# Hybrid attention, recurrence and expert block on one core: router products inside the output projection, slot tables by one-hot products, 20 weight slots, a scatter that adds

## The diff under test

The rows x1 are no longer normalised before they are used. Gains are folded into the router weights and into the transposed rows, and the factor 1/rms of a token goes into the logits and, by a table, into the expert's activation. The transposes and router products of panel b run during panel b+1; those of the last panel come behind it. The slot table (row, 1/rms and gate for each slot) is made on chip by products of one-hot matrices in place of indirect writes to DRAM. x1 is stored twice as half rows of 1,024 values: one copy is what the gather reads, the other (sum_rows) is the destination to which each tile's scatter adds its gated results. The expert weights have 20 slots: two sets of eight for gate and up, and four for down; 12 chunks of expert 0 and eight of expert 1 are issued before any expert is computed, the first of them during wo2. At the end the sums are read and normalised.

```diff
         mT = at(U, KD, T)
...
         x1 = at(YATT, NT, D)
...
-        e_ring = [mem[:, RING + s * E_CHUNK:RING + (s + 1) * E_CHUNK] for s in range(2)] + \
-            [streamed[:, s * E_CHUNK:(s + 1) * E_CHUNK] for s in range(E_CHUNKS - 2)]
...
-        yfin = [at(a, 2, D) for a in (RING, U, U + 2 * D, U + 4 * D)]
...
+        MOE = U + 12288
+        xg, xgT = at(MOE, HALF), at(MOE + HALF, 8, 2, R)
+        yb = at(MOE + 2 * HALF, HALF)
...
+        yfin = [at(U + t * D, D) for t in range(NT)]
...
+        u_slots = [slot_in_mem(U + i * E_CHUNK) for i in range(4)]
+        high_slots = [slot_in_parts(HIGH + i * E_CHUNK) for i in range(4)]
+        low_slots = [slot_in_parts(LOW + i * E_CHUNK) for i in range(4)]
+        split_slots = [slot_in_parts(W_PARTS + i * E_CHUNK) for i in range(2)]
+        ring_slots = [slot_in_mem(RING + i * E_CHUNK) for i in range(2)]
+        x1_slots = [slot_in_mem(YATT + i * E_CHUNK) for i in range(4)]
+        in_slots = [u_slots + [high_slots[0], low_slots[0], high_slots[1], low_slots[1]],
+                    ring_slots + split_slots + x1_slots]
+        down_slots = [high_slots[2], low_slots[2], high_slots[3], low_slots[3]]
...
+            def load_in(expert, q, b):
+                rows = q * E_CK * P
+                for c, w in ((2 * q, w_gate), (2 * q + 1, w_up)):
+                    src = w[bass.ds(expert, 1), rows:rows + E_CK * P, :].rearrange("e (p k) n -> p (e k n)", p=P)
+                    sp.dma_start(in_slots[b][c], src).then_inc(in_loaded[b][c], 16)
+            def load_down(expert, c):
+                src = w_down[bass.ds(expert, 1), :, :].rearrange("e (p k) n -> p k (e n)", p=P)[:, c, :]
+                sp.dma_start(down_slots[c], src).then_inc(down_loaded[c], 16)
             for name, (start, chunks, _) in PANEL.items():
...
                 for g in range(chunks):
+                    if name == "wo2" and g in (2, 6):
+                        sp.wait_ge(merged_ready, 16)
+                        load_in(0, g // 4, 0)
                     load(start + g, width, w[g * CK * P:(g + 1) * CK * P, c0:c0 + width])
...
-            def expert_weights(tile, expert):
...
-                for c in range(E_CHUNKS):
...
-                        for r, v in ROOM[c]:
...
-                        sp.wait_ge(e_done, tile * E_STEPS + (step + 1 - E_STEPS))
...
-                    sp.dma_start(e_ring[c], src).then_inc(e_loaded[c], 16)
...
-                    sp.wait_ge(slots_written, 16 * 2 * NT)
...
-                        sp.dma_start(table_u[half * R:half * R + R], by_tile[:, :, 2 * half:2 * half + 2]) \
...
-            ROOM = [[(low_ready, len(SPLIT))]] * 2 + [[(chunks_done, FRONT)]] * (E_CHUNKS - 2)
-            expert_weights(0, 0)
...
-                expert_weights(tile, tile)
+            start, _, _ = PANEL["wo3"]
+            for g, q in ((2, 2), (4, 3)):
+                sp.wait_ge(chunks_done, start + g)
+                load_in(0, q, 0)
+            sp.wait_ge(chunks_done, start + 6)
+            for c in range(2):
+                load_down(0, c)
+            sp.wait_ge(low_ready, len(SPLIT))
+            sp.wait_ge(chunks_done, FRONT)
+            for c in range(2, 4):
+                load_down(0, c)
+            for q in range(2):
+                load_in(1, q, 1)
+            sp.wait_ge(squared, 4 + 4 * NT)
+            sp.wait_ge(x1T_ps, KD)
+            sp.wait_ge(x1_stored, 16 * NT)
+            sp.wait_ge(sum_stored, 16 * (NT - 1))
+            sp.wait_ge(yb_sent, 16)
+            for q in range(2, 4):
+                load_in(1, q, 1)
+            def next_in(tile, expert, b):
+                for q in range(E_IN // 2):
+                    sp.wait_ge(e_done, tile * E_STEPS + (q + 1 - 2 * E_STEPS))
+                    load_in(expert, q, b)
+            def next_down(tile, expert):
+                for c in range(4):
+                    sp.wait_ge(e_done, tile * E_STEPS + (E_IN // 2 + c + 1 - E_STEPS))
+                    load_down(expert, c)
+            with sp.Fori(0, N_EXP // 2 - 1) as i:
+                next_down(i * 2 + 1, i * 2 + 1)
+                next_in(i * 2 + 2, i * 2 + 2, 0)
+                next_down(i * 2 + 2, i * 2 + 2)
+                next_in(i * 2 + 3, i * 2 + 3, 1)
+            next_down(N_EXP - 1, N_EXP - 1)
...
-                    expert_weights(i + OVER, e)
...
+                    for q in range(E_IN // 2):
...
+                    for c in range(4):
...
-                sp.dma_start(yfin[t].rearrange("p c d -> p (c d)"),
-                             y2_d[4 * P * t:4 * P * (t + 1), :].rearrange("(p c) d -> p (c d)", c=4)) \
+                sp.dma_start(yfin[t], sum_d[2 * P * t:2 * P * (t + 1), :].rearrange("(p c) d -> p (c d)", c=2)) \
                     .then_inc(yfin_loaded[t], 16)
             for t in range(NT):
                 sp.wait_ge(fin_dve, t + 1)
...
+            pool.wait_ge(x1_ready, 4 * NT)
...
+            pool.dma_start(x1_panel(sum_d, 3), x1[:, :, 3 * T:4 * T]).then_inc(yb_sent, 16)
...
+            pool.wait_ge(x1_stored, 16 * NT)
+            pool.wait_ge(sum_stored, 16 * (NT - 1))
...
+            def gather(rows):
+                pool.indirect_dma_start(out=xg, out_offset=None, in_=x1_d,
+                                        in_offset=bass.IndirectOffsetOnAxis(ap=rows, axis=0),
                                         bounds_check=last_row, oob_is_err=False).then_inc(xg_loaded, 16)
...
+            pool.wait_ge(table_ready, 1)
+            gather(gather_u)
+            pool.wait_ge(table_ready, 2)
...
             def send_tile(tile):
                 pool.wait_ge(xgT_ps, tile * 2 + 2)
...
+                nc.gpsimd.tensor_copy(gather_u, table[:, bass.ds(tile + 1, 1), 0]).then_inc(next_rows, 1)
+                once_written(next_rows, tile * 2 + 1)
+                gather(gather_u)
                 pool.wait_ge(yb_sent, tile * 16 + 16)
+                nc.gpsimd.tensor_copy(current.unsqueeze(1), table[:, bass.ds(tile, 1), :]).then_inc(tile_row, 1)
+                nc.gpsimd.tensor_copy(scatter_u, table[:, bass.ds(tile, 1), 0]).then_inc(tile_row, 1)
                 pool.wait_ge(y_act, tile + 1)
                 pool.wait_ge(y_dve, tile + 1)
...
-                pool.indirect_dma_start(out=y2_d, out_offset=bass.IndirectOffsetOnAxis(ap=scatter_u, axis=0),
-                                        in_=yb, in_offset=None,
...
+                once_written(tile_row, tile * 3 + 2)
+                pool.indirect_dma_start(out=sum_d,
+                                        out_offset=bass.IndirectOffsetOnAxis(ap=scatter_u, axis=0),
+                                        in_=yb, in_offset=None, bounds_check=last_row, oob_is_err=False,
+                                        compute_op=ALU.add).then_inc(yb_sent, 16)
...
+            def pair(bank, k, ks, weights, first, second):
+                nc.tensor.matmul(bank[0:R, :], lhsT=weights[0], rhs=first, start=k == 0, stop=k == ks - 1)
+                return nc.tensor.matmul(bank[R:2 * R, :], lhsT=weights[1], rhs=second, start=k == 0, stop=k == ks - 1)
+            def x1_transposes(b, bank):
+                for t in range(NT):
+                    pe.wait_ge(x1_ready, NT * b + (t if b == 3 else NT - 1) + 1)
+                    for kk in range(4):
+                        last = nc.tensor.transpose(banks[bank + kk][:, t * P:(t + 1) * P],
+                                                   x1[:, t, (4 * b + kk) * P:(4 * b + kk + 1) * P], ident)
+                        if t == NT - 1:
+                            last.then_inc(x1T_ps, 1)
+            def router(b, bank):
+                pe.wait_ge(wr_scaled, 1)
+                pe.wait_ge(x1T_act, 2 * b + 2)
+                pe.wait_ge(x1T_dve, 2 * b + 2)
+                for i in range(2):
+                    k = 4 * b + 2 * i
+                    last = pair(banks[bank], i, 2, (wr[:, k, :], wr[:, k + 1, :]), x1T[:, 2 * i, :], x1T[:, 2 * i + 1, :])
+                last.then_inc(router_ps, 1)
             for b in range(4):
-                by_token(f"wo{b}", mergedT, (lambda g: [(merged_ready, CK * g + CK)]) if b == 0 else None)
...
+                bank = PANEL[f"wo{b - 1}"][2] if b else None
+                for g, _ in enumerate(by_token(f"wo{b}", mergedT, (lambda g: [(merged_ready, CK * g + CK)])
+                                               if b == 0 else None)):
+                    if b and g == 1:
+                        x1_transposes(b - 1, bank)
+                    if b and g == 4:
+                        router(b - 1, bank)
+            pe.wait_ge(logits_sum, 3)
+            x1_transposes(3, 4)
+            router(3, 4)
+            pe.wait_ge(logits_sum, 4)
             for t in range(NT):
-                last = nc.tensor.transpose(banks[5][:, t * P:(t + 1) * P], logitsT[:, t * P:(t + 1) * P], ident)
+                last = nc.tensor.matmul(banks[5][:, t * 36:(t + 1) * 36], lhsT=logitsT[:, t * P:(t + 1) * P],
```

(141 more changed lines are left out.)

351 lines of the change are left out of this document (133 added, 218 removed).

## The program it belongs to

```python
    h = rmsnorm(x, g_norm1[l])
...
    merged = jax.nn.sigmoid(ga) * (y_att @ w_pa[l]) + jax.nn.sigmoid(gb) * (y_rec @ w_pb[l])
    x = x + merged @ w_o[l]
    x = x + hier_moe(rmsnorm(x, g_norm2[l]), w_grp[l], b_grp[l], w_exp[l], b_exp[l], w_gate[l], w_up[l], w_down[l])
return rmsnorm(x, g_final)

def hier_moe(t, ...):
    p_grp = softmax(t @ w_grp + b_grp)
    grp, p_g = argmax(p_grp), max(p_grp)
    logit_e = (t @ w_exp + b_exp).reshape(n, 4, 8)[arange(n), grp]
    p_e, e_idx = top_k(softmax(logit_e), 2)
    gate = p_g * p_e / sum(p_e)
    eid = grp * 8 + e_idx                      # tokens are sorted by expert
    a, u = ragged_dot(xs, w_gate, sizes), ragged_dot(xs, w_up, sizes)
    y = ragged_dot(silu(a) * u, w_down, sizes) * gate
    return segment_sum(y, tok)
```

## Baseline

| what | value |
|---|---|
| median of three runs | 2707.19 us |
| the profiled execution: time / span | 2712.02 us / 2710.2 us |
| mean granted TensorE clock | 0.934 of full speed |
| PE busy | 2342.8 us (86%) |
| DVE / ACT / POOL busy | 845.6 / 587.5 / 285.1 us |
| DMA traffic | 585.54 MB, of it 529.75 MB in the queue of weights |

### Its profile

The page is one execution under the profiler, slowest core; times in us unless marked ns, Lnnn a source line. Parts: engine busy times, 40 slices in busy tenths (PEclk is TensorE's granted clock), DMA queues, the critical chain, the costliest instruction groups (busy, mean ns, idle before and its releaser), DMA issues.

```text
span 2710.2 us, 26574 instructions
## 1 busy us (share of the span) xinstructions
PE 2342.8 (86%) x10232; PEld 1494.7 (55%) x10232; DVE 845.6 (31%) x1424; ACT 587.5 (22%) x863; POOL 285.1 (11%) x498
## 2 busy tenths in 40 slices
PE   6999889999899998989999959888888888888782
PEld 5646667787777877768778723333333333333331
DVE  3357555224663246664443240000000000000004
ACT  4202343323332233332222211111111111111111
POOL 0021000001441014410000011000000010000000
PEclk9999999999999999999999968999999999898886
DMA  4222212222222222234532358999999999999994
GB/s 163 68 70 86 70 61 79 78 96 91 78 78 86 94 86 78 78 140 171 202 98 94 106 199 329 404 406 409 408 411 409 409 411 410 403 403 397 395 389 199
DMA packets 139968, 585.54 MB, mean 216 GB/s; under 512 B 25472, under 2 KB 27680, under 8 KB 84336
## 3 DMA queue, kind: packets, MB, share of 16 engines
q1 hardware_dynamic: 122464, 529.75, 51.0%
q10 hardware_dynamic: 9312, 34.98, 3.3%
q0 software_dynamic: 8112, 19.72, 2.3%
HBM read 565.98 MB, written 35.72 MB: 222 GB/s over the span
## 4 chain that ended last, share of the span: by engine, by line
PE 55%; DMA 30%; DVE 8%; ACT 3%; issue 2%; POOL 1%; SPq 1%; ACTq 0%; POOLq 0%; DVEq 0%
DMA streamed<-w_up 29%; PE bank L555 29%; PE bank L576 9%; PE bank L832 8%; PE bank L679 2%; ACT parts L886 1%; DVE parts L1184 1%; PE bank L726 1%; PE bank L665 1%; DMA mem<-x 1%; PE bank L784 1%; DVE mem L1363 1%; SPq L379 1%; PE bank L730 1%; PE bank L820 0%
## 5 line engine op out<-in xcount | busy, mean ns | idle before, releaser
L555 PE MATMUL bank<-parts 128*128 128x512 f32 x3648 | 872.7, 400 | 20.2 <-ACT mem L1017 6.3
L555 PEld LDWEIGHTS bank<-parts 128*128 128x128 f32 x3648 | 698.1, 192 | 174.9 <-issue 10.4
L832 PE MATMUL bank<-streamed,mem 128*64 128x512 f32 x1280 | 639.6, 653 | 165.8 <-DMA streamed<-w_up 150.2
L833 PE MATMUL bank<-streamed,mem 128*64 128x512 f32 x1280 | 641.5, 655 | 0.0
L832 PEld LDWEIGHTS bank<-streamed,mem 128*64 128x64 f32 x1280 | 183.2, 150 | 574.5 <-issue 554.7
L1184 DVE TENSOR_TENSOR parts<-mem,parts 128x1024 fp32r<-128x1024 f32 (+1 forms) x208 | 259.6, 1250 | 684.4 <-ACT parts L886 682.6
L886 ACT ACTIVATE parts<-mem 128x1024 fp32r<-128x1024 f32 (+1 forms) x208 | 218.2, 1051 | 831.6 <-PE bank L555 521.9
L576 PE MATMUL bank<-parts 128*128 128x512 f32 x1152 | 263.5, 391 | 3.0 <-DVE parts L1184 3.0
L576 PEld LDWEIGHTS bank<-parts 128*128 128x128 f32 x1152 | 217.4, 189 | 48.7 <-DVE parts L1184 3.5
L1560 DVE TENSOR_TENSOR mem<-bank,mem 64x512 f32<-64x512 f32 x32 | 22.2, 693 | 650.7 <-ACT mem L1134 650.7
L833 PEld LDWEIGHTS bank<-streamed,mem 128*64 128x64 f32 x1280 | 182.9, 150 | 0.0
(11 more groups left out here) (234 smaller groups left out, 1811.5 us busy)
## 6 DMA issues: line engine op xcount, KB each, us to landing
streamed<-w_down SPq DMA_DIRECT2D x128, 1024.0 KB, 24.8
streamed<-w_gate SPq DMA_DIRECT2D x96, 1024.0 KB, 25.4
streamed<-w_up SPq DMA_DIRECT2D x96, 1024.0 KB, 27.3
mem<-w_in SPq DMA_DIRECT2D x136, 512.0 KB, 3.3
mem<-w_gate SPq DMA_DIRECT2D x32, 1024.0 KB, 24.9
mem<-w_up SPq DMA_DIRECT2D x32, 1024.0 KB, 26.9
mem<-w_o SPq DMA_DIRECT2D x32, 512.0 KB, 3.6
gates<-mem ACTq DMA_DIRECT2D x10, 1024.0 KB, 3.9
```

The source lines that it names most:

```text
L555: last = nc.tensor.matmul(banks[bank + f][:, :], lhsT=ww[:, kk, f * P:(f + 1) * P], rhs=xx[:, k, :], start=k == 0 and i == 0, stop=k == CK ...
L832: nc.tensor.matmul(banks[bank][0:R, :], lhsT=x[:, k, :], rhs=first, start=k == 0, stop=k == ks - 1)
L833: return nc.tensor.matmul(banks[bank][R:2 * R, :], lhsT=x[:, k, :], rhs=second, start=k == 0, stop=k == ks - 1)
```

## On the chip

The edit saved 2.3% of the run time.

The kernel takes 2645.23 us (median of four runs, 2642.77 to 2646.25) against 2708.16 us before: ratio 0.9769, 95% interval 0.9757 to 0.9781, or 62.9 us less. The profiled execution took 2645.92 us with a span of 2644.1 us.

A forecast was written before the change was run, and what follows sets the result against it. The prediction took expert weight transfers to bound the last 1,080 us. Earlier transfers and a shorter PE tail 39, minus 8 for adding, plus 20 at the end gave 51 us less, trimmed to 49: 2658 us, range 2634 to 2686.

The forecast's parts named there:

- transfers begin earlier and 8 chunks fewer are left, at the old rate: Expert weights: transfers resume near 1625 with 364 chunks left at 2.73 us each, ending near 2619 instead of 2653.
- prefetch that falls on the w_o loads: Early weight loads: some may fall on the w_o loads, so 49 us less instead of 51.
- The change keeps that rate: Expert stage: weight transfers stay at 2.73 us a chunk; only their start and end move.
- 8 us for the adding scatter: Expert stage: the adding scatter reads the rows that it adds to; 8 us of extra DMA time allowed.
- The earlier start of the experts: Routing, between last w_o product and first expert product: first expert starts near 1606, 27 us earlier.
- 20 chunks instead of 12 are loaded by then: Expert weights: 20 chunks loaded when transfers resume near 1625, so 364 are left, taking 994 us.
- The tail behind the last landing, 9 to 4 us: After the last weight landing: down weights come last, input products run under them, PE's tail shrinks.
- The end, 20 us less: From last scatter to the end: half the bytes and no additions leave about 23 of 43 us.
- The strongest way in which it could have ended slower: Expert stage: adding scatter blocks shared DMA engines 3 us or more per expert, 96 us, about 2755; slower 0.05.

## Review

### Why the prediction was right, and where its steps missed

The time lay inside the predicted range (2634 to 2686 us) and 13 us below the predicted 2658: the forecast of 49 us less stands against 62.9 measured. The earlier start, PE's tail and the end came out near their sizes. The rate of the weight transfers did not: two effects of 38.7 and 24.3 us act on it, of which the prediction had one at nothing and the other at 8 us. They are of opposite sign and cancel in part. That the time fell into the range is partly luck: with the adding scatter at the 8 us that were allowed for it, and all else as measured, it would have been 2629 us, below the range.

**The main cause.** The kernel is bound by weight transfers in its last 1,000 us, so it is shorter by what starts them earlier, by what quickens them, and by what shortens the end. The largest single term is a gather that writes 128 partitions instead of 64: with it alone in the kernel before, 2668.1 us against 2706.8, 38.7 us less. Next comes the routing: with the eight early chunks away and the same total time, the chunks of expert 1 are issued from 1606.0 instead of 1639.5, 33.5 us earlier. Then a shorter end (17.3 us). Against them the adding scatter costs 24.3 us: the changed kernel takes 2620.9 us with a storing scatter, which leaves the residual rows and one of the two expert results out of the output, and 2645.2 with the adding one.

| term, us less | forecast | in the profiled executions |
|---|---|---|
| transfers begin earlier and 8 chunks fewer are left, at the old rate | 34 | 35.8 |
| change of the rate of transfers | -8 | 9.2 |
| PE's tail behind the last landing | 5 | 3.8 |
| the end, from the last scatter on | 20 | 17.3 |
| prefetch that falls on the w_o loads | -2 | not measured apart |
| sum | 49 | 66.1 (medians: 62.9) |

**"The change keeps that rate": wrong.** The prediction held the rate of transfers constant at 2.73 us a chunk, since bytes and DMA share would stay. This was the step that failed. From the first weight chunk issued behind expert 0's first products to the last landing (372 chunks before, 364 after) a chunk takes 2.73 us before and 2.70 after, but the near match is the sum of two changes: 2.63 in the kernel before with the half-row gather over 128 partitions alone, 2.64 in the changed kernel with a storing scatter. The DMA share was indeed 1.01 in all, but a full share hides slow packets. Beside the old gather a weight packet of 8 KB took 367 ns, away from it 315; with half rows over 128 partitions 313 and 314. Splitting the rows but keeping 64 partitions changed nothing (2709.4 against 2708.0 us), so it is the partitions. The Trainium skill, SBUF — State Buffer, section "Door 1: The DMA port swizzle (why `[64,N]` ≈ `[32,N]`)", says that partitions 0 to 63 are reached through only eight of SBUF's 16 DMA ports, and by that the gather's packets crowd ports that weights also need; the runs agree in that the loss goes away with the second half of the partitions, but which port a packet took no trace shows.

**"8 us for the adding scatter": too small.** It costs 24.3 us. Of the 4 KB packets of the expert stage, the 1,794 that add took 327 ns each on the mean and the 1,824 of the gathers 159; with a storing scatter all took 161. 166 ns times 1,794 packets, over 16 engines and 28 experts, is 0.66 us an expert, or 21 us over 32; this is an estimate from these packets. The Trainium skill, DMA: Bandwidth & Descriptors, section "Rules for kernel authors", says that an accumulating DMA reads its destination and writes it later. The doubled packet time would fit such a read; the counted HBM reads are the same, 560.8 MB, with adding and with storing, and do not show it.

**The earlier start of the experts: right.** Forecast 1606, measured 1604.6; the routing stretch was forecast at about 40 us behind the projection and took 41.1. Inside the projection 13 us more were forecast: it ended at 1563.4 with the router products in it and at 1550.5 with them behind it, 12.9 us. Most of the gain of 29.2 us lies ahead of the slot table. Two lines of the chain before, the last products of the selection and the first gather:

```profile
1599.38 1.72 PE bank L812 x8
...
1626.01 3.62 DMA mem<-h_rows,mem
```

From the end of the projection to the end of these products it is 47.6 us before, 36.8 in the kernel with all router products behind the projection, and 17.5 in the changed kernel: no normalising ahead of the transposes and a shorter chain bring 10.9 us, and the router products moved into the projection bring 6.3 net of what they add there. From those products to the landing of the first gather it is 28.5 us before and 20.6 after: the table made on chip brings 7.9. About 3 us more are no gain: the projection of the profiled execution before ended at 1553.5, and at 1550.5, 1549.2 and 1550.0 in three variants with no more work up to there. The shorter transposes behind the gather bring the last 1.2 us. With the router products behind the projection the kernel took only 3.1 us more, 2648.4, as the first gather became shorter by 4.5 us.

**"20 chunks instead of 12 are loaded by then": true, and worth nothing in this order of the queue.** The prediction put the restart of transfers at 1625, and it was 1625.5; it counted 364 chunks from there, and the sum of the two (34 us) was about right. But with the early set taken away the kernel took 2645.3 us, the same; with never more than 12 chunks under way, 2644.0. The 20 filled slots leave the DMA engines idle for 18 us while expert 0 runs, and the early chunks stretch the first gather from 4.9 to 9.4 us. The reason that the prediction gave for 1625, that the down slots come free only as expert 0 ends, holds because the queue has expert 1's down chunks ahead of expert 2's gate and up chunks, whose slots are free after each of expert 0's first steps. Without the early set the first such slot was refilled 6.2 us after the first product (1599.8 to 1606.0); with the gate and up chunks first in the queue the changed kernel could begin near 1611, up to 15 us earlier than it did. This is an estimate, and that order was not run.

**The tail behind the last landing, 9 to 4 us: right in size, but not for its reason.** The last down chunk landed at 2654.9 before (forecast 2653), and the last scatter follows 9.5 us later before and 5.7 us later after. The reason given was that the down weights now come last, with the input products done under them. But they came last before as well: the last w_up landed at 2645.0 there and at 2599.9 after, in both kernels 9.9 us ahead of the last down chunk. And the kernel before with the half-row gather over 128 partitions alone has the same tail of 5.7 us (2613.35 to 2619.03). Part of the longer tail is PE's clock: from 2653 to 2655 us of the kernel before it was granted 0.50 of full speed, and down products on the chain took 0.85 us each; from 2601 us on in the kernel after it was granted 1.00, and they took 0.42.

**The end, 20 us less: nearly right.** 17.3 us less were measured, counted from the start of the last scatter, and 19.3 counted from its landing. The wait for the first rows fell from 12.4 to 4.75 us and the additions are gone; the last scatter itself takes 4.69 instead of 2.68 us, of which adding is 1.0 (it takes 3.69 us in the changed kernel where it stores).

In sum, for the last landing: 33.5 us by the earlier issue, 35.6 by the gather (from the first issue of the refill to the last landing 979.8 us with it alone, 1015.4 before), less 23.3 by adding (last landing 2609.9 against 2586.2 us, first issue 1625.5 against 1625.2), together 45.8; the two kernels show 45.0. With 3.8 for the tail and 17.3 for the end that is the 66.1 us of the spans. The strongest way in which it could have ended slower, an adding scatter that costs 3 us or more an expert, did not come true; it cost 24.3 / 32 = 0.76 us. The 2755 us given for that case count the scatter twice: 96 us on top of a sum that holds 8 for it already would give about 2746.

### What to carry to other kernels

Where a stream of transfers sets the time, a small DMA beside it is judged by the partitions it writes and by what it does to its neighbours' packets, not by its bytes: 0.5 MB at most an expert cost 1.2 us of a 32.7 us stream because it went to 64 partitions. Before adding prefetch slots, see which load stands next in the queue and when its slot comes free: here one that waited for a late slot held back eight whose slots were free, and the loads moved ahead of it only left a hole of 18 us behind them. An adding scatter saves a pass at the end but pays about twice the packet time on shared engines, here more (24.3 us) than the whole end got shorter (17.3 us). A storing scatter with the new gather and routing and the old end was not run.

### What the runs showed of the hardware

- Gather packets into 64 partitions slow 8 KB weight packets beside them from 315 to 364-367 ns; into 128 partitions they do not (313 ns).
- An adding 4 KB packet takes 327 ns, a storing one 160. The weight packets beside adding packets are not slowed (314 ns).
- With a storing scatter and 128 partitions the stream holds its rate. The page's row of GB/s in 40 slices stays within 418 to 421 in the changed kernel with the storing scatter, while the changed kernel itself falls from 416 to 403 and the one before from 411 to 389, as its slices 26 to 39 show. Why the rate falls late in the two is open. The Trainium skill, DMA: Bandwidth & Descriptors, section "Where 436 GB/s comes from", puts the ceiling of the ports at 435 GB/s; the highest full slice here is 421.
- The DMA share read 1.01 at 402, 404, 410, 419 and 420 GB/s alike: it cannot tell a slow stream from a fast one.
